# Wide groups of 410 columns in the convolution blocks, constants on ScalarE's queue, and three moves in the order of the work

## What was changed

In blocks 3 to 7 the `gc` and `xa` groups become five of 410 columns, over all 2,050 columns of `hT` with the halo among them, so the halo matmuls, their copies and their product are left only for blocks 0 to 2. The gain row and the identity are loaded from ScalarE's DMA queue. At the start of the attention the loads of the x tiles 2 and 3 and of the final gain go behind the first DMA transposes. VectorE copies the transposed memory tiles 17 and 18 after block 3's products instead of before. At the end, TensorE runs the first half of tile 14's product ahead of transposing tile 15's shares, and ScalarE copies these after tile 13's sum of squares.

```diff
-    GROUPS += [(kind, _j, tg) for tg in range(4) for kind in ("gc", "xa")]
+    GROUPS += [(kind, _j, c) for c in range(5) for kind in ("gc", "xa")]
+GW = 410
...
+        def pe_wide(e, kind, j, c):
+            bi = BNO[kind, j]
+            slot = bi % NSLOT
+            if c == 0:
+                e.wait_ge(s_wb[slot], 16 * (bi // NSLOT + 1))
+            ps = pe_bank(e, (kind, j, c))
+            for k in range(8):
+                ins = e.matmul(out=ps[:, 0:GW], lhsT=wblk[:, slot, k, :], rhs=hT[:, k, c * GW:(c + 1) * GW],
+                               start=(k == 0), stop=(k == 7))
+            ins.then_inc(s_mm, 1)
...
+            pe_out(e, 14, 0)
             pe_PT(e, 15)
-            pe_out(e, 14, 0)
             pe_out(e, 14, 1)
...
-                for tg in range(4):
-                    pe_group(e, "gc", j, tg)
-                    pe_group(e, "xa", j, tg)
-                    if tg == 0:
-                        pe_halo(e, j)
+                for c in range(5):
+                    pe_wide(e, "gc", j, c)
+                    pe_wide(e, "xa", j, c)
...
+        def act_wide(e, j, c):
+            s = pairno(j, c)
+            e.wait_ge(s_of["xa"], s - 1)
+            act_evict(e, ("gc", j, c), gcs[:, s % 2, 0:GW], AF.Copy, width=GW)
...
         # act_end, behind the root of tile 13
+            act_PT(e, 15)
             e.wait_ge(s_xa2, 30)
...
         # act_attention
-            act_PT(e, 15)
             act_sqb(e, 13)
             act_end(e)
...
         def act_prog(e):
+            e.dma_start(out=grow[0:1, :], in_=gmix_d).then_inc(s_grow, 16)
+            e.dma_start(out=ident32, in_=ident_d).then_inc(s_ident, 16)
             e.wait_ge(s_const, 5)
...
+        def dve_wide(e, j, c):
+            n = GNO["xa", j, c]
+            s = pairno(j, c)
+            e.wait_ge(s_of["gc"], s + 1)
+            e.wait_ge(s_mm, n + 1)
+            if c == 0:
+                e.wait_ge(s_cv, 12 * (j - 1))
+            e.tensor_tensor(out=yrow(j)[:, c * GW:(c + 1) * GW], in0=psf[n % 3][:, 0:GW], in1=gcs[:, s % 2, 0:GW],
+                            op=ALU.mult).then_inc(s_of["xa"], 1)
...
         # dve_conv, blocks 3 to 7
+                e.wait_ge(s_of["xa"], pairno(j, 4) + 1)
...
-            dve_back(e, 17)
-            dve_back(e, 18)
             for j in range(3, 8):
-                for tg in range(4):
-                    dve_y(e, j, tg)
-                    if tg == 0:
-                        dve_yh(e, j)
+                for c in range(5):
+                    dve_wide(e, j, c)
                 if j == 3:
+                    dve_back(e, 17)
+                    dve_back(e, 18)
...
         def sp_prog(e):
-            e.dma_start(out=grow[0:1, :], in_=gmix_d).then_inc(s_grow, 16)
-            e.dma_start(out=ident32, in_=ident_d).then_inc(s_ident, 16)
             for i in range(4):
                 sp_x(e, i)
...
             for t in range(2):
                 sp_x1(e, t)
-            e.dma_start(out=gfin, in_=gfin_d).then_inc(s_gfin, 16)
-            for t in range(2, NX1):
-                sp_x1(e, t)
             for n in range(NT):
...
                 if n < NT - 1:
                     sp_xT(e, n)
-                if 3 <= n < NT - 1:
+                if n < 2:
+                    sp_x1(e, n + 2)
+                elif 3 <= n < NT - 1:
                     sp_x1(e, n + 1)
+                if n == 0:
+                    e.dma_start(out=gfin, in_=gfin_d).then_inc(s_gfin, 16)
```

More of the change, by code:

```diff
@@ L87, with last_group @@
 GROUPS += u_groups(6) + u_groups(7)
+GW = 410
+def last_group(kind, j):
+    return (kind, j, 4 if kind in ("gc", "xa") and j >= 3 else 3)
 GNO = {g: n for n, g in enumerate(GROUPS)}
@@ L270, in yrow @@
             return ybuf[:, j % 2, :]
-        def haloat(j):
-            return 4 * j if j < 3 else 0
         def tbank(i):
@@ L346, in pairno @@
             return KNO["gc", j, tg] - 1
-        def haloes(j):
-            return max(1, j - 1)
         def head(m):
@@ L423, in pe_halo @@
                 e.wait_ge(s_hh, 1)
-            if j >= 3:
-                e.wait_ge(s_gch, haloes(j - 1))
-            c = haloat(j)
+            c = 4 * j
             for kind, off in (("gc", c), ("xa", c + 2)):
@@ L431, in pe_halo @@
                                    start=(k == 0), stop=(k == 7))
-            if j >= 2:
+            if j == 2:
                 ins.then_inc(s_halo, 1)
@@ L757, in act_gc, with act_halo @@
             act_evict(e, ("gc", j, tg), gcs[:, s % 2, :], AF.Copy)
[L759 to L764, removed]
+        def act_halo(e):
+            e.wait_ge(s_halo, 1)
+            e.activation(out=gch[:, 0:12], in_=psf[3][:, 0:12], func=AF.Copy).then_inc(s_gch, 1)
         def act_gb(e, j, tg):
@@ L904, in act_main @@
             act_square(e, 14)
-            act_halo(e, 0)
+            act_halo(e)
             act_gc(e, 1, 2)
@@ L927, in act_main @@
                         act_evict(e, ("vt", c, 0), vT[:, c, :], AF.Copy, width=256)
-                for tg in range(4):
-                    act_gc(e, j, tg)
-                    if tg == 0:
-                        act_halo(e, j)
+                for c in range(5):
+                    act_wide(e, j, c)
                 if j == 3:
@@ L1026, in dve_y @@
             e.wait_ge(s_mm, n + 1)
-            if j >= 3 and tg == 0:
-                e.wait_ge(s_cv, 12 * (j - 1))
             e.tensor_tensor(out=yrow(j)[:, 2 + tg * 512:2 + (tg + 1) * 512], in0=psf[n % 3][:, :],
                             in1=gcs[:, s % 2, :], op=ALU.mult).then_inc(s_of["xa"], 1)
+        def dve_wide(e, j, c):
[7 more added lines that the diff above has]
+                            op=ALU.mult).then_inc(s_of["xa"], 1)
         def dve_yh(e, j):
-            e.wait_ge(s_gch, haloes(j))
-            c = haloat(j)
+            e.wait_ge(s_gch, 1)
+            c = 4 * j
             e.tensor_tensor(out=yrow(j)[:, 0:2], in0=gch[:, c:c + 2], in1=gch[:, c + 2:c + 4], op=ALU.mult).then_inc(s_yh, 1)
@@ L1042, in dve_conv @@
                 e.wait_ge(s_convw, 16)
-            e.wait_ge(s_of["xa"], pairno(j, tg) + 1)
-            e.wait_ge(s_yh, j + 1)
+            if j < 3:
+                e.wait_ge(s_of["xa"], pairno(j, tg) + 1)
+                e.wait_ge(s_yh, j + 1)
+            else:
+                e.wait_ge(s_of["xa"], pairno(j, 4) + 1)
             if s >= 2:
@@ L1340, in pool_blocks @@
                     kind, j = BLOCKS[bi - NSLOT]
-                    last = GNO[kind, j, 3] + 1
+                    last = GNO[last_group(kind, j)] + 1
                     if kind in ("gc", "xa") and j < 3:
```

## What the kernel has to compute

```python
def reference(x, mem, ...):
    h = rms_norm(x, norm_mix_g)
    proj = h @ w_in                                  # D=1024 -> 7*1024
    gb, gc, xa, za, u, v, zb = split(proj)           # 1024 columns each
    a = gb * causal_depthwise_conv(gc * xa, conv_w)  # 3 taps: tokens t-2, t-1, t
    a = a * silu(za)
    b = chunked_spatial_gating(gelu(u), gelu(v), ...) * silu(zb)
    x = x + concat([a, b]) @ w_out
    h, m = rms_norm(x, norm_x_g), rms_norm(mem, norm_mem_g)
    q, (k, vv) = h @ w_q, split(m @ w_kv)            # 4 heads of 256, 256 memory rows
    x = x + softmax(q k^T / 16) vv @ w_xo
    return rms_norm(x, norm_final_g)
```

## Where the time went without the edit

| | |
|---|---|
| time, median of 3 runs | 688.42 us (688.29 to 688.8) |
| the profiled execution's own time | 688.1 us |
| its span, slowest core | 686.5 us (cores: 684.0 to 686.5) |
| granted TensorE clock, mean | 0.997 to 0.999 by core |
| TensorE matmul busy | 669.0 us, 97% |
| VectorE busy | 380.8 us, 55% |
| ScalarE busy | 289.4 us, 42% |
| chain that ended last | TensorE 92%, DMA 4%, VectorE 2%, issue 1%, ScalarE 1% |

### Its profile

How to read it: one execution, slowest core, us unless ns; L and a number is a source line. 1 busy time by engine, 2 the same in 40 slices (tenths; PEclk the granted TensorE clock), 3 DMA queues, 4 the chain that set the end, 5 groups by cost and what they waited for, 6 DMA issues and landing times.

```text
span 686.5 us, 11737 instructions; the slowest of 8 cores (684.0 to 686.5 us)
## 1 busy us (share of the span) xinstructions
PE 669.0 (97%) x3678; PEld 327.3 (48%) x3678; DVE 380.8 (55%) x846; ACT 289.4 (42%) x614; POOL 175.2 (26%) x263
## 2 busy tenths in 40 slices
PE   7799999999999999999999999999999999999995
PEld 3565444475444444554444444444444444444443
DVE  4574688522644636333457676583555555555556
ACT  5562343242322223222577777743343234323345
POOL 2001265220313213010356566650110101010100
PEclk9999999999999999999999999999999999999999
DMA  8891269960095840419092040075253445344413
GB/s 209 214 273 28 38 77 129 153 91 1 3 146 76 146 63 10 69 16 153 2 145 40 5 74 1 1 157 104 64 122 110 108 123 124 107 107 124 120 35 123
DMA packets 57102, 63.29 MB, mean 92 GB/s; under 512 B 33617, under 2 KB 39889, under 8 KB 57042
## 3 DMA queue, kind: packets, MB, share of 16 engines
q0 software_dynamic: 17632, 27.56, 27.8%
q1 hardware_dynamic: 39266, 34.46, 18.7%
q10 hardware_dynamic: 144, 0.52, 0.2%
HBM read 74.10 MB, written 8.39 MB: 120 GB/s over the span
## 4 chain that ended last, share of the span: by engine, by line
PE 92%; DMA 4%; DVE 2%; issue 1%; ACT 1%; SPq 0%; DVEq 0%; POOLq 0%; ACTq 0%
PE ps L388 46%; PE ps L507 15%; PE ps L530 8%; PE ps L479 8%; PE ps L551 7%; PE ps L444 2%; DMA sb_regB<-w_in 2%; DMA sb_mixT<-x 1%; PE ps L493 1%; PE ps L466 1%; PE ps L458 1%; DMA sb_regA<-sb_regA 1%; PE ps L369 1%; PE ps L405 1%; DVE sb_regB L986 1%
## 5 line engine op out<-in xcount | busy, mean ns | idle before, releaser
L388 PE MATMUL ps<-sb_regA,sb_regB 128*128 128x512 bf16 x1480 | 333.0, 378 | 0.7 <-DMA sb_regB<-w_in 0.7
L388 PEld LDWEIGHTS ps<-sb_regA,sb_regB 128*128 128x128 bf16 x1480 | 140.9, 97 | 161.5 <-issue 0.9
L507 PE MATMUL ps<-sb_wout,sb_mixT 128*128 128x512 bf16 x512 | 113.1, 379 | 0.0
L751 ACT ACTIVATE sb_regB<-ps 128x512 bf16<-128x512 f32 x80 | 47.6, 596 | 99.0 <-PE ps L388 84.7
L507 PEld LDWEIGHTS ps<-sb_wout,sb_mixT 128*128 128x128 bf16 x512 | 50.1, 98 | 59.9
L751 ACT ACTIVATE sb_mixT<-ps 128x512 bf16<-128x512 f32 x64 | 38.2, 597 | 86.4 <-PE ps L388 86.4
L1355 POOL TENSOR_TENSOR sb_mixT<-sb_mixT,sb_regB 128x512 bf16<-128x512 bf16 x32 | 37.0, 1156 | 142.4 <-DVE sb_regB L1058 140.1
L1051 DVE SCALAR_TENSOR_TENSOR sb_regB<-sb_regB,sb_convw 128x512 bf16<-128x512 bf16 x56 | 59.1, 1056 | 6.2 <-DVE sb_regB L1047 0.5
L530 PE MATMUL ps<-sb_regB,sb_regA 128*128 128x512 bf16 x256 | 58.0, 379 | 0.8 <-DMA sb_regA<-sb_regA 0.8
L1029 DVE TENSOR_TENSOR sb_regB<-ps,sb_regB 128x512 bf16<-128x512 f32 x28 | 19.3, 690 | 70.8 <-PE ps L388 70.7
L479 PE MATMUL ps<-sb_wout,sb_regA 128*128 128x512 bf16 x256 | 56.6, 379 | 0.0
(11 more groups left out here) (133 smaller groups left out, 654.3 us busy)
## 6 DMA issues: line engine op xcount, KB each, us to landing
sb_regB<-w_in POOLq DMA_DIRECT2D x48, 256.0 KB, 7.4
sb_mixT<-x SPq DMA_DIRECT2D x16, 512.0 KB, 7.1
sb_regA<-x SPq DMA_DIRECT2D x16, 512.0 KB, 4.3
out<-sb_regA SPq DMA_DIRECT2D x14, 512.0 KB, 2.6
sb_wout<-w_kv POOLq DMA_DIRECT2D x4, 1024.0 KB, 13.7
sb_wout<-w_out POOLq DMA_DIRECT2D x4, 1024.0 KB, 12.3
sb_wout<-w_qt POOLq DMA_DIRECT2D x1, 2048.0 KB, 20.4
sb_wout<-w_xo POOLq DMA_DIRECT2D x1, 2048.0 KB, 20.4
```

Of the source, the lines that this page charges most:

```text
L388: ins = e.matmul(out=ps[:, :], lhsT=wblk[:, slot, k, :], rhs=hT[:, k, 2 + tg * 512:2 + (tg + 1) * 512], start=(k == 0), stop=(k == 7))
L507: ins = e.matmul(out=psf[S1B[cg]][:, :], lhsT=mixT[:, jc, t * 128:(t + 1) * 128], rhs=wout[:, jc, cg * 512:(cg + 1) * 512], start=(n == 0) ...
L751: e.activation(out=out, in_=psf[n % 3][:, 0:width], func=func).then_inc(s_of[g[0]], 1)
```

## Forecast, written ahead of the run

TensorE was taken to bound the kernel, busy 97% of the span. The terms 1.65 + 0.6 + 0.8 + 0.2 = 3.25 us gave 685.2 us, range 684.2 to 686.9.

## On the chip

New time over old: 0.997, so close to no change.

| | before | after |
|---|---|---|
| time, median (16 runs each) | 688.39 us | 686.57 us |
| ratio after to before, 95% interval | | 0.997 (0.9963 to 0.9977) |
| the profiled execution's own time | 688.1 us | 686.55 us |
| its span, slowest core | 686.5 us | 684.9 us |

The medians are over all 16 executions each; the ratio leaves out the slow ones (728.51 us before; 814.95 and 822.24 us after, with four cores at a granted clock of 0.82 to 0.86). The ratio is worth 2.07 us (688.39 x 0.003), between 1.58 and 2.55 us: faster, but by two thirds of the 3.25 us that were forecast.

What follows compares the result with a forecast made beforehand.

Steps and rivals of the forecast that it cites:

- The wide groups: Blocks 3 to 7: 14.20 us of matmuls a block become 13.87 us, no new eviction wait; 1.65 us less over five blocks.
- a part that was priced at nothing: Moving VectorE's copies of the memory tiles after block 3's products: ends no wait of TensorE, 0 us.
- The start: SyncE's queue without the two constants: rows of x start 0.83 us earlier, partly hidden behind warming matmuls; 0.6 us counted.
- My strongest way to slower: Start: gain row lands 3.2 us later, delaying first transposes as much; 689.0 us. Slower by over 0.2% was given 0.03.
- The wait of the first transposed tile: Attention's start: TensorE's single 0.8 us wait goes once x rows and final gain queue behind that tile; 0.8 us.
- The end: Before the last transposes of the shares: a product run first fills the 0.09 us gap and their 0.62 us; some 0.2 us.
- ScalarE's later copy: At the end: ScalarE's copy of tile 15's shares, moved later, arrives just in time; no cost counted.

## Review

### Why the prediction was right in direction and its gain 1.2 us too large

The main cause of the gain is the wide groups (of 410 columns, in blocks 3 to 7) with the memory tiles' copies out of their way: they take 1.73 us off TensorE's path on every core (566.37 to 564.64 us between the transposes of the memory tiles and those of tile 14's shares). The loads of the constants come next. The forecast was 685.2 us, in a range of 684.2 to 686.9, a gain of 3.25 us; the median came to 686.57 us, and the ratio to the kernel before is worth 2.07 us.

- **The wide groups, 1.65 us forecast.** Right, in mechanism and size: the sum was 14.20 us a block for 64 matmuls of 512 columns and the two-column ones, against 13.87 us for 80 of 410 columns; these took 13.87 us, and a block became 0.35 us shorter. That no new wait on their evictions would come held only because of a part that was priced at nothing: with the wide groups alone TensorE waited in block 3 for a product that stood behind VectorE's copies of the memory tiles, and the same stretch took 565.1 us. Moving the copies ends no wait of the kernel before, as was said, but it keeps one of the new kernel away, worth some 0.47 us.
- **The start, 0.6 us forecast.** The term was 0.83 us by which the rows start earlier, less a part guessed to be hidden. The size holds by the traces; the picture was incomplete. With the loads of the gain row and the identity moved alone the kernel was 1.24 us faster (0.62 to 1.86), and over six profiles (four with these loads on SyncE's queue, two on ScalarE's) the memory tiles' transposes start 0.6 us earlier on average. What I had not seen is that the identity would arrive at 8 to 9 us instead of 3 to 4 us, behind the first x tiles, and that the first transposes would start 2.4 us later. This did not matter, because the x tiles set the pace again by the fifth tile. My strongest way to slower was a gain row that lands 3.2 us later and delays all that follows; the gain row was there by 2.58 us, it was the identity that came late, and the loss was made up.
- **The wait of the first transposed tile, 0.8 us forecast.** TensorE's wait was to go with the loads of x tiles and the final gain put behind the first transposes by DMA. The mechanism is right, the wait went from all cores. The term was read on one core, the slowest of one profile, and taken for the kernel's: only two of eight cores had the wait. With these loads moved alone the time fell by 0.41 us (1.03 faster to 0.21 slower), so the size was some 0.4 us too large.
- **The end, 0.2 us forecast.** This is the step that failed: the end became 0.75 us longer on every core, 0.95 us of the missing 1.2 us. Of these the order of the work, which the step argued, has 0.60 us (0.40 lost, not 0.2 gained); the other 0.35 us are told below. The argument was that a product run first would fill the some 0.2 us in which TensorE stood idle or started slowly. It did not ask what that product waits for. Its bank is free only after VectorE has added tile 13's first half, and VectorE does that after tile 15's shares, the very work that the old order waited for. With the order at the end changed alone the end grew by 0.40 us; with the addition put ahead of the shares in the changed kernel the 0.93 us of waiting went, and the end came back to 16.15 us, as long as before the change. There TensorE waited 0.19 us for ScalarE's later copy, which was to arrive just in time; a pause of VectorE falls on the way to that copy, so how late it is by itself stays open.
- **The other 0.35 us at the end** nobody could read from the diff. VectorE's program became 15 instructions shorter with the wide groups (1,766 against 1,781), and a pause of 0.40 us, 0.35 more than the usual 0.05 between a wait's end and the next instruction, moved onto the reciprocal of tile 15's shares. With fifteen idle waits added the reciprocal was on time and the end 0.35 us shorter, on all eight cores.

By the traces the pieces are 1.73 us in the middle and 0.6 us at the start, less 0.75 us at the end, 1.58 us together, and what the rows give on the cores that had the wait. How much that last term is in the time is left open; its interval is wider than itself. By the timings the four parts alone give 1.03 + 0.41 + 1.24 - 0.28 = 2.40 us, and some 2.9 us with the 0.47 us of the copies' move, against 2.07 us (1.58 to 2.55) for the whole; each of the four is uncertain by some 0.6 us, so this sum neither confirms nor refutes the one by the traces.

### What to carry to other kernels

Before an instruction is put forward to fill a gap, list every wait it brings along, and see where each releaser stands in its own engine's program: here it stood behind the work that made the gap. A wait in the profile of the slowest core is a term of the sum only if the other cores have it too. And when groups get shorter, check the engine that frees their banks at the seam of two stages: a copy that cost nothing before may need to move along.

### What the runs showed of the hardware

VectorE pauses 0.40 us at certain places of its instruction stream, counted with its waits, where 0.05 us are usual between the end of a wait and the next instruction: in the changed kernel at positions 187, 315, 1467, 1595 and 1723, in the kernel before at 187, 699 and 1339, each on all eight cores, and all of them multiples of 128 from the first. In none of the eight profiles does an instruction behind an ended wait, with VectorE free, have such a gap at another position. Not every position of the series shows it: at some VectorE waits for others, and where it has a queue of work the gap is shorter (some 0.2 us at 827 in the changed kernel) or none (at 827 in the kernel before). Shifting the stream by 15 instructions moved the pause off the path and took 0.35 us off the end. The Trainium skill, "Runtime: NRT & Kernel Launch", section "Instruction fetch mechanics", says that each engine's instruction memory is refilled in blocks of 256 instructions and that crossing a block's end is mostly hidden. The steps of 128 positions and the 0.40 us on the path differ from this. The traces also record loads of the kind "instruction"; the line of the changed kernel's page (packets, MB, share of the time) is

```profile
q14 instruction: 29, 0.24, 0.1%
```

These are 29 loads of 8 KB, and VectorE, ScalarE, GpSimd and SyncE together have 3,751 instructions in that trace, some 29 times 128. In the changed kernel and in the one with the wide groups alone, where the instruction at 1723 is the reciprocal of tile 15's shares, one such load starts 0.63 to 0.69 us after it does, on all 16 cores. So it is likely that VectorE's instructions come in blocks of 128 and that the pause stands where one block ends; that the load causes the pause is not shown, since the load comes after it.

A small load issued on another engine's queue was not served ahead of large ones here: the identity (64 KB), issued at 1.62 us on ScalarE's queue, was first read at 8.99 us on core 6 (7.93 to 8.99 us over the cores), past the first x tile (5.74 us) and the second (8.79 us on that core); on all eight cores it was 0.2 us behind the second. On SyncE's queue, ahead of the x tiles, it was issued at 1.48 us and there at 4.08 us. The gain row, issued at 1.07 us on ScalarE's queue, arrived by 2.58 us.
